# Key and query norm jobs placed among the input products, and softmax reciprocals spread by TensorE, in a two-layer diffusion trunk

### What is the reference?

```python
proj = rms_norm_modulated(x) @ w_in            # 1024 -> 1568: cq, ckv, krope, u, gq, gk, gv
q_mla = rms_norm(cq) @ w_q_up                  # 6 heads of 64 + 32 rotary dimensions
k_nope, v_mla = split(concat(cache_ckv, rms_norm(ckv)) @ w_kv_up)
gq, gk = rope(rms_norm(gq per head)), rope(rms_norm(gk per head))   # 6 and 2 heads of 64
mla_out  = softmax(q k^T) v                    # 6 heads; latents also read 128 cached tokens
fnet_out = real(fft2(u over tokens, channels)) # 4 groups of 64
gqa_out  = softmax(gq gk^T) gv                 # 6 heads
x = x + gate1 * (concat(mla_out, fnet_out, gqa_out) @ w_out)
x = x + gate2 * ((silu(h @ w_gate) * (h @ w_up)) @ w_down)          # 2816 hidden
```

### Which lines change?

**Input products.** `IN_TILES` is reordered: gk and the three gq tiles first, gv last. The first twelve products go group by group, four tiles each (`tile_of`), the rest tile by tile as before. POOL may reuse the slots of the first four weight units only after twelve products.

**Twelve gk and gq jobs move into the input products.** Job `r` has its sum of squares behind product `6 + 5r//2` (`job_at`): PE, ACT and DVE get its instructions there, in two banks (6, 7) that the products do not use. SP loads a job's five pieces between the weight loads; the rotary table is loaded once per group into `win_tab`, so a group's first job waits until the four of the group before are done. Input, squares and output lie in buffers of their own or in `wk`. DVE's high parts of the DFT weights (`dft_high`) come behind the twelve jobs. Only cq, ckv and the rotary jobs stay in stage 4.

**`u` is loaded back earlier**, when the twelve jobs are done, into the space of `rs` and `nt`, which those jobs use; it no longer waits for the last input product. DVE's fold is reordered so that the context part (`u_split` 1) is released before the latent part, and the sign table is waited for at the end.

**The mix.** Numerators go to `s_o` as (heads x 64) rows and sums to `s_sum`, two DMAs per part instead of one, and a piece of two heads is then one load. The first four pieces are loaded before the last head has ended. The reciprocals stay on chip: for a piece `q` PE spreads six rows over 64 partitions each with products of a column of the identity (`rc_rows`, banks 4 and 6), DVE multiplies by PSUM, ACT makes the high part, DVE the low part one piece later. Seven `rc_rows` stand ahead of the output products, eleven behind the first four. The first twelve output products go group by group, four tiles each (`out_tile`). The second modulation is prepared behind the mix loop. Three units of `w_out` are loaded between the pieces.

```diff
+def tile_of(e):
+    return (e % FIRST, e // FIRST) if e < FIRST * G else divmod(e, G)
-R_JOBS = ([("cq", 0, g) for g in range(G)] + [("ckv", 0, g) for g in range(G)]
-          + [("gk", 0, g) for g in range(G)] + [("gq", m, g) for m in range(3) for g in range(G)]
+R_JOBS = ([(("gk", 0, g) if m < 0 else ("gq", m, g)) for g in range(G) for m in range(-1, 3)]
+          + [("cq", 0, g) for g in range(G)] + [("ckv", 0, g) for g in range(G)]
           + [("rope", t, g) for t in range(2) for g in range(G)])
+def job_at(r):
+    return 6 + 5 * r // 2
...
 def load_r(r):
-    if 2 <= r < R_PAIRED:
+    if 2 <= r < R_WIN or R_WIN + 2 <= r < R_NORMED:
         sp.wait_ge(r_dve, l * len(R_JOBS) + r - 1)
...
+        if r % FIRST == 0:
+            if r:
+                sp.wait_ge(r_dve, l * len(R_JOBS) + r)
+            sp.dma_start(win_tab[:, :, :], a["t_rope_gqa"][:, :, cols(g)]).then_inc(tab_loaded, 16)
...
+for u in range(9):
+    load_in(u)
+sp.wait_ge(nx_done, l * (2 * G * DK) + G * DK)
+for r in range(4):
+    load_r(r)
+for u in range(9, N_IN):
+    load_in(u)
+    load_r(u - 5)
+for i in range(3):
+    load_dft(i)
+    load_r(8 + i)
+load_r(11)
+load_dft(3)
...
+# PE: behind each input product e (ACT and DVE alike)
+for r in range(R_WIN):
+    if job_at(r) == e:
+        r_stat(r)
...
+# PE: the Fourier part
+pe.wait_ge(u_split, 2 * l + 1)
 for i in range(A_TILES):
+    if i == 1:
+        pe.wait_ge(u_split, 2 * l + 2)
...
+# SP: the mix
+for i in range(4):
+    load_mix(i)
+store_o(2 * HEADS - 1, 1)
+store_o(2 * HEADS - 1, 2)
...
+# PE: the reciprocals
+def rc_rows(q):
+    if q >= 2:
+        pe.wait_ge(mix_norm, l * G * DK + normed(rc_tile(q - 2)))
+    for j in range(3):
+        row = head_rows(k)[0] * 9 + 3 * g + j
+        for h in range(2):
+            sel = ident[0:108, row + 9 * h:row + 9 * h + 1].to_broadcast([108, VD])
+            ins = nc.tensor.matmul(ps[VD * h:VD * (h + 1), RC_BANK[q % 2], j * P:(j + 1) * P], sel,
+                                   sums[0:108, 1, :], start=True, stop=True)
...
+# DVE: one piece of the mix, low part of the piece before behind it
+nc.vector.tensor_tensor(wk[:, i % 4, :], wk[:, i % 4, :], ps[:, RC_BANK[q % 2], 0:GW], ALU.mult)
+if i:
+    mix_low(i - 1)
...
-m, g = divmod(n, G)
+m, g = out_tile(n)
```

More of the change, by code:

```diff
@@ L169, in norms_before @@
 def norms_before(e):
-    n = e - E_QUP
-    return range(4 + 2 * n // 5, 4 + 2 * (n + 1) // 5) if e < EVJ - 1 else range(4 + 2 * n // 5, R_NORMED)
-assert sorted(r for e in range(E_QUP, EVJ) for r in norms_before(e)) == list(range(4, R_NORMED))
+    return {E_QUP + 4: [R_WIN + 4], E_QUP + 9: [R_WIN + 5]}.get(e, [])
 ADA_PRE = 4
@@ L504, in load_r @@
                         if g == 0:
-                            first = [x_[0] for x_ in IN_TILES].index(kind)
-                            wait_ev_stored(range(G * first, G * (first + (3 if kind == "cq" else 2))))
+                            u0 = first_tile(kind)
+                            wait_ev_stored([e_of(u, g_) for u in range(u0, u0 + (3 if kind == "cq" else 2))
+                                            for g_ in range(G)])
                         k = 3 if kind == "cq" else 2
@@ L552, in _ @@
                         .then_inc(unit_loaded[(U_QUP + k) % STAGES], 16)
-                for r in range(2, R_PAIRED):
+                for r in range(R_WIN + 2, R_NORMED):
                     load_r(r)
@@ L561, in _ @@
                 settle(sp)
-                for r in range(R_PAIRED, len(R_JOBS)):
+                for r in range(R_NORMED, len(R_JOBS)):
                     load_r(r)
@@ L958, in r_root @@
                     act.wait_ge(stat_mm, l * R_NORMED + r + 1)
-                    root(l * STATS + G + r, 4 + r % 2, {"cq": QR, "ckv": KVR}.get(kind, 64))
+                    root(l * STATS + G + r, stat_bank(r), {"cq": QR, "ckv": KVR}.get(kind, 64))
                 def r_store(r):
@@ L1070, in _ @@
                     out_group(l * NHEADS + NHEADS - 1, l * HEADS + HEADS - 1, 1, j)
+                for i in range(G * DK):
+                    g, k = i // DK, K_ORDER[i % DK]
+                    if is_fnet(k):
+                        act.wait_ge(mix_loaded[i % 4], l * MIX_LOADS[i % 4] + MIX_AFTER[i])
+                    else:
+                        act.wait_ge(mix_norm, l * G * DK + normed(i))
+                    nc.scalar.activation(h_hi[:, k, cols(g)], wk[:, i % 4, :], ACT.Copy).then_inc(mix_hi, 1)
                 norm_x(l * STATS + STATS - G, l * (2 * G * DK) + G * DK, 1, l * (G * DK))
@@ L1312, in r_end @@
                     nc.vector.memset(eps_t[:, 3:4], 0.0).then_inc(r_dve, 1)
+                for r in range(R_WIN):
+                    r_job(r)
+                    r_end(r)
+                for i in range(N_DFT):
+                    dft_high(i)
+                dve.wait_ge(u_loaded, (l + 1) * 16)
+                dve.wait_ge(ev_mm, l * EVJ + E_DFT)
+                nc.vector.tensor_copy(u_hi[:, :, 0:CTX], u_raw[:, :, 0:CTX]).then_inc(fold_done, 1)
+                up, down = u_raw[:, :, CTX + 1:CTX + HL], u_raw[:, :, T - 1:CTX + HL:-1]
@@ L1578, in _, with r_stat @@
-                pe.wait_ge(u_split, l + 1)
+                def r_stat(r):
+                    kind, t, g = R_JOBS[r]
+                    k = {"cq": 3, "ckv": 2}.get(kind, 1)
+                    pe.wait_ge(r_sq, l * R_NORMED + r + 1)
+                    if r >= 2:
+                        pe.wait_ge(stat_y0, l * STATS + G + r - 1)
+                    for i in range(k):
+                        ins = nc.tensor.matmul(ps[:, stat_bank(r), 0:GW], (ones if k > 1 else head_ones)[:, :],
+                                               wk[:, sq_slot(r) + i, :], start=(i == 0), stop=(i == k - 1))
+                    ins.then_inc(stat_mm, 1)
@@ L1610, in _ @@
                 ins.then_inc(ev_mm, 1)
[L1612 to L1624 removed]
+                r_stat(R_WIN)
                 for i in range(N_DFT):
```

408 lines of the change are left out of this document (227 added, 181 removed).

### What does the profiler show before the change?

The page is one execution under the profiler, slowest core; times in us unless marked ns, Lnnn a source line. Parts: engine busy times, 40 slices in busy tenths (PEclk is TensorE's granted clock), DMA queues, the critical chain, the costliest instruction groups (busy, mean ns, idle before and its releaser), DMA issues.

```text
span 3908.5 us, 48884 instructions
## 1 busy us (share of the span) xinstructions
PE 3444.0 (88%) x17432; PEld 2965.7 (76%) x17432; DVE 1765.8 (45%) x2750; ACT 719.8 (18%) x1286; POOL 882.3 (23%) x526
## 2 busy tenths in 40 slices
PE   6697489996869999999959884999958799999998
PEld 3696445553869999999949862555548799999998
DVE  1404766665253433433360176666642633433343
ACT  2212333332030000000031131333311200000001
POOL 1421011111342222222142101111121422222220
PEclk9897789998989999999979896999979899999999
DMA  5113833432301111111002257333241111111111
GB/s 176 56 59 106 268 102 116 117 99 76 88 28 38 38 43 43 43 43 42 23 26 86 76 185 199 94 105 116 71 118 41 33 43 43 43 43 43 43 32 48
DMA packets 315300, 301.94 MB, mean 77 GB/s; under 512 B 67402, under 2 KB 262004, under 8 KB 315172
## 3 DMA queue, kind: packets, MB, share of 16 engines
q1 hardware_dynamic: 285220, 263.21, 23.3%
q10 hardware_dynamic: 29952, 37.17, 2.6%
HBM read 250.55 MB, written 49.90 MB: 77 GB/s over the span
## 4 chain that ended last, share of the span: by engine, by line
PE 78%; DVE 9%; issue 7%; SPq 3%; DMA 2%; ACT 1%; DVEq 0%; ACTq 0%
PE ps L1500 20%; PE ps L1502 20%; PE ps L1501 20%; PE ps L1732 8%; PE ps L1752 4%; DVE neg_max L1352 3%; PE ps L1541 2%; SPq L501 1%; DVE h_hi L1163 1%; PE ps L1772 1%; PE ps L1717 1%; PE ps L1716 1%; SPq L663 1%; PE ps L1526 1%; SPq L664 1%
## 5 line engine op out<-in xcount | busy, mean ns | idle before, releaser
L1500 PE MATMUL ps<-h_hi,w_hi 128*128 128x384 f32 (+1 forms) x3072 | 1064.6, 347 | 224.5 <-DVE h_lo L1165 134.4
L1501 PE MATMUL ps<-h_lo,w_hi 128*128 128x384 f32 (+1 forms) x3072 | 1050.2, 342 | 0.0
L1502 PE MATMUL ps<-h_hi,w_lo 128*128 128x384 f32 (+1 forms) x3072 | 1049.2, 342 | 0.0
L1500 PEld LDWEIGHTS ps<-h_hi,w_hi 128*128 128x128 f32 (+1 forms) x3072 | 585.5, 191 | 238.7 <-issue 107.8
L1501 PEld LDWEIGHTS ps<-h_lo,w_hi 128*128 128x128 f32 (+1 forms) x3072 | 585.1, 190 | 8.0
L1502 PEld LDWEIGHTS ps<-h_hi,w_lo 128*128 128x128 f32 (+1 forms) x3072 | 584.3, 190 | 3.2
L1440 DVE SCALAR_TENSOR_TENSOR x<-ps,lmod,x 128x384 f32<-128x384 f32 (+2 forms) x768 | 366.3, 511 | 332.6 <-PE ps L1502 332.6
L1464 DVE TENSOR_TENSOR wk<-ps,wk 128x384 f32<-128x384 f32 x132 | 73.6, 558 | 850.0 <-PE ps L1502 845.6
L829 POOL CAST w_hi<-w_stage 128x1024 fp32r<-128x1024 f32 x120 | 124.7, 1039 | 1070.0 <-PE ps L1502 707.2
L1025 ACT ACTIVATE p_t<-ps 128x512 f32<-128x512 f32 (+1 forms) x456 | 264.5, 580 | 505.3 <-PE ps L1502 265.9
L1500 PE MATMUL ps<-act_hi,w_hi 128*128 128x384 f32 x1056 | 356.9, 338 | 0.0
(11 more groups left out here) (244 smaller groups left out, 4184.7 us busy)
## 6 DMA issues: line engine op xcount, KB each, us to landing
ada_buf<-in_w_ada SPq DMA_DIRECT2D x96, 512.0 KB, 7.2
w_stage<-in_w_ffn_gate SPq DMA_DIRECT2D x44, 512.0 KB, 3.9
w_stage<-in_w_ffn_up SPq DMA_DIRECT2D x44, 512.0 KB, 3.8
w_stage<-in_w_ffn_down SPq DMA_DIRECT2D x44, 512.0 KB, 3.6
s_in<-ev_p ACTq DMA_DIRECT2D x66, 192.0 KB, 1.9
w_stage<-in_w_in SPq DMA_DIRECT2D x24, 512.0 KB, 4.0
ada_w<-in_w_ada SPq DMA_DIRECT2D x4, 2048.0 KB, 17.0
w_stage<-in_w_out SPq DMA_DIRECT2D x16, 512.0 KB, 5.1
```

The lines of the kernel that those rows point to most:

```text
L1500: nc.tensor.matmul(out, wh, xh, start=first, stop=False)
L1501: nc.tensor.matmul(out, wh, xl, start=False, stop=False)
L1502: return nc.tensor.matmul(out, wl, xh, start=False, stop=last)
```

### What were the times without the change?

| what | value |
|---|---|
| median of three runs | 3910.36 us |
| time of the profiled execution | 3910.42 us |
| its span, first to last instruction | 3908.5 us |
| PE busy | 3444.0 us (88%) |
| PEld, DVE, POOL, ACT busy | 2965.7, 1765.8, 882.3, 719.8 us |
| chain that ended last | PE 78%, DVE 9%, issue 7%, SPq 3%, DMA 2%, ACT 1% |
| mean granted TensorE clock | 0.937 of full speed |

### What was expected?

PE was 78% of the chain of waits, busy in some stages and standing in others; gains of 9.0 + 9.0 + 37.5 + 10 = 65.5 us a layer, twice that 131 off 3910.4, gave 3779 us, range 3745 to 3845.

### Faster or slower?

New time over old: 0.966, so faster.

The changed kernel takes 3775.3 us (median of four runs, 3774.0 to 3778.4) against 3909.6 (3907.0 to 3916.1) before: a ratio of 0.966, with an interval of 0.964 to 0.967. The forecast was 3779. The profiled execution took 3774.25 us with a span of 3772.4, 136.1 less than the span before.

The account below looks back on a forecast made before the run.

Parts of the forecast that it names:

- the gap behind tile 7: Input products: PE waits for the first moved job's squares, charged 3.5 us; sign named as 3 to 4 us.
- the gap behind the fourth output tile: Output products: PE's fifth tile waits for DVE's first addition, behind the last piece and second modulation; charged 5 us.
- the first maximum of attention: Start of attention: sign that its first maximum comes near 432 instead of 487.7; after 445 would be wrong.
- the spreads: Mix: PE products spreading reciprocals, sign of 0.2 to 0.25 us each; above 0.35 would be wrong.
- Input products: Input-product stage: one clock ramp, no gap but one, twelve sums at 0.64 us each added; 9.0 us gained a layer.
- I charge nothing: Input products, later sums: the longest job round, 9.2 us, fits within three tiles, 12.5, so no PE wait.
- The rival on PE's waits: Input products: PE waits 2.5 us for each of eleven sums, 27 us less gained, 3833 us; chance 0.10.
- Fold: Before the Fourier part: latent products start 7.6 us after the input products instead of 15.3; 9.0 gained a layer.
- Second projections: Second projections to attention: without the moved jobs, attention starts 75.5 us after the first query product; 37.5 gained a layer.
- the rotary tail: Before attention: three rotary slots wait for stores behind ACT's last copy; last store starts at 60.3, maximum 15.2 later.
- Mix: Mix and output products: spreads at 1.3 to 2.0 us a piece, wait for later groups gone; 10 gained a layer.
- the rival's 10.9 a layer: Mix: POOL's splits of three w_out units hold DVE, costing 10.9 us a layer, 3801 us; chance 0.06.

Follow-up runs that it names:

- e4: Changed kernel with POOL's low-part subtractions for weight units 6 to 12 cut to 32 columns; 3769.8 us, 0.965 of the kernel before.
- e3: Changed kernel with the twelve sums of squares placed later in PE's list (behind tiles 8 to 35); 3757.3 us, 0.961 of the kernel before.
- e5: Changed kernel with each spread's six products ordered three per half instead of halves by turns; 3781.1 us, 0.968 of the kernel before.
- e6: Changed kernel with the second modulation ahead of the mix pieces and three output additions between the last pieces; 3767.4 us, 0.965 of the kernel before.
- e7: Kernel before with the four exchanged-row loads of each gk and gq job made one load; 3910.0 us, ratio 1.000.
- e9: Kernel before with DVE's three rotation steps of each gk and gq job cut to 32 of 384 columns; 3895.0 us, ratio 0.997.
- e11: Changed kernel with later sums, earlier modulation and additions, and latent and rotary stores issued between ACT's copies; 3737.7 us, 0.958 of the kernel before.
- e1: Changed kernel with its mix and output products put back as before; 3813.2 us, 0.976 of the kernel before.

### Why was the prediction right, and where it was not?

The time was right to 4 us, partly by luck. The terms came 9 short of their sum, and two of them missed in opposite directions, the input products by 8 a layer and the mix by 5. And the two kernels' profiled executions differ by 14 that my sum did not have and should not have had. Of the signs that I had named, the gap behind tile 7, the empty stretch of some 7 us ahead of the Fourier part and the gap behind the fourth output tile came; the first maximum of attention came at 439.9 instead of near 432, the spreads at 0.134 instead of 0.2 to 0.25.

*Input products: 9.0 forecast, 0.9 and 0.5 measured.* This is the step that failed. "I charge nothing" for the later sums rested on a round of 9.2 us. The round at the first change of group took 15.2 us (sum at 179.2 for 0.65, next squares done at 195.0), because its DVE steps, and those of the job before, lay beside POOL's four splits (e4). The forecast had that lock in the mix and not here. Second, neither this wait nor the 3.4 that I did charge was given the low clock after it, though I had priced a ramp for the same stage: e3 won 11.6 and 9.7 a layer, where the waits alone make 6.0 and 6.9, and the low clock behind them 3.4 in each. The sums themselves cost 0.65 each, as I had it. And without the first wait my own figure was 195.8 - 9.0 - 3.5 = 183.3, which e3 took in its first layer (185.4 in its second, where the low clock at the start lasted 6.1 us): no gap but these two. The 3.5 that I charged was 3.4 and 4.1 here, but 4.5 to 5.6 in e5 and e6, whose lists for this stage are the same.

The rival on PE's waits named this mechanism and mis-sized it, at eleven waits of 2.5 us; there was one wait more than forecast, of 2.6 us.

*Fold: 9.0 against 8.2 and 8.1.* Right in each step: latent products 7.3 us after the end (forecast 7.6), context products between. Where the missing 0.8 went these rows do not tell.

*Second projections: 37.5 against 36.3 and 37.8.* The size was right, since the jobs left whole; the reason that I gave for their pace was wrong. SP's 4.7 us a job followed from something else: DVE paced them, and ACT and PE stood close behind (e7, e9). What I forecast for the rotary tail, three slots and stores behind the last copy, is what the chain shows; its parts were less exact, a first store of 5.95 us where I had 2.5, and 13.2 from the last store to the maximum where I kept 15.2.

*Mix: 10 against 15.8 and 14.5.* Spreads at full clock cost 0.80 a piece (2.41 / 3); I had taken 1.3 to 2.0, and 0.8 was outside my bounds. At low clock they cost 1.37 (4.11 / 3). The new wait was where I put it and took 3.35 instead of 5; the low clock behind it I had left out. POOL's splits did lock DVE here:

```profile
897.28 2.54 POOL L847 TENSOR_TENSOR w_lo<-w_stage,w_hi 128x1024 fp32r<-128x1024 f32 x1
897.54 0.54 DVE L1554 TENSOR_TENSOR wk<-wk,ps 128x384 f32<-128x384 f32 x1
898.00 2.23 DVE L1545 TENSOR_TENSOR h_lo<-wk,h_hi 128x384 fp32r<-128x384 f32 x1
900.76 2.83 PE L1944 MATMUL ps<-sums,ident 108*64 108x128 f32 x24 [1.08 <-DVE wk L1554]
905.89 3.65 DVE L1545 TENSOR_TENSOR h_lo<-wk,h_hi 128x384 fp32r<-128x384 f32 x2 [2.07 <-DMA wk<-s_fnet]
```

The multiply that reads PSUM takes 0.54 inside POOL's subtraction, the low part behind it 2.23 (0.55 alone), and the next multiply comes too late for PE's next spread: 1.08 us. So POOL held PE here by about 1 us; the rival's 10.9 a layer did not come. The last row is a wait that I did not forecast. The last low part of the first group stands in DVE's list behind the wait for the next group's first Fourier piece, which SP had issued right behind a weight load of 512 KB; 2.07 of PE's 3.37 us ahead of the first output product are this wait. It is again DVE's order, and no run here tries another.

### What carries over to other kernels?

Work that is moved under another engine's products brings its whole round along: read which instructions of other engines will lie beside its steps in the new place (here POOL's subtractions beside DVE's steps), above all where several slots come free at once and a helper engine runs in a burst. Give a sum in PE's list the slack of the worst round, and price a wait on PE with the low clock that follows it. And where jobs follow one another at a steady period, look for the list without idle time before blaming the one that issues them: e7 cost one small edit, and leaving out half of SP's issues was worth nothing.

### What did the runs show that I had not expected?

A whole feed-forward pass can run 1.2% slower, with the clock shown as 1.00. The products on `h` then take 340 ns instead of 336 in the groups by line, those on `act` 338 in both passes (kernel before, a window of 76 us of the first layer, then one of 75 of the second):

```profile
L1500 PE MATMUL ps<-h_hi,w_hi 128*128 128x384 f32 x97 | 33.0, 340 | 0.0
...
L1500 PE MATMUL ps<-h_hi,w_hi 128*128 128x384 f32 x96 | 32.3, 336 | 0.0
```

From one activation of the gate to the sixth after it takes 76.05 us instead of 75.09, and the pass some 9 us more. Of the 28 passes in the 14 profiles here five were so: one each in the kernel before and e11 (first layer) and in e1, e7 and e9 (second layer). No edit touches this part, so it does not come with one of them, and nothing here shows its cause. It is 9.5 of the 10.9 us above. So by the marks the edited stages are worth some 122 us; the medians lie 134 apart (128 to 140 by the interval of the ratio), and how many of their executions had such a pass is not known.

After PE's wait of 2.6 us ahead of 195.16 the granted clock was at 0.50, which is 1.2 GHz, and the products lay 0.32 us apart instead of 0.17 (columns of the earlier trace rows):

```profile
195.16:198.20 3.04, 3.04 (x8) 2.43 (x9) 2.00 (x4) 2.41 (x5) 1.18 (x2) 0.50 1.10 363
```

After the wait of 3.4 us they lay so from 147.5 to 150.4.
